# The last unit of a mixture-of-experts stage: weight blocks regrouped so that each block serves all four experts, and multiplied block by block

### What is the reference?

```python
N_GROUPS = 4; EXPERTS_PER_GROUP = 8; TOP_K_IN_GROUP = 2; EXPERT_HIDDEN = 256

def hier_moe(x, ...):
    ...  # a group per token, and two experts of it; gate is zero elsewhere
    for g in range(N_GROUPS):
        h = silu(einsum('td,edf->tef', t, w_gate[g])) * einsum('td,edf->tef', t, w_up[g])
        y = y + einsum('tef,efd->td', h * gate[:, g, :, None], w_down[g])

for l in range(2):
    mix = hybrid_mixer(x, ...)
    x = layer_norm(ALPHA * x + mix, ln1_g[l], ln1_b[l])
    moe = hier_moe(x, ...)
    x = layer_norm(ALPHA * x + moe, ln2_g[l], ln2_b[l])
```

### Which lines change?

For the last unit of each layer, the gate-and-up block number `part` now holds rows 256\*part to 256\*part+255 of all four experts, and TensorE waits for one block at a time, multiplies its part of the contraction for all four experts, and gives the block free. The two down blocks hold one half of the output columns each for all four experts. TensorE waits for the first, does down, sum and both shares of half 0, and then waits for the second and does the same with half 1. Each block of the last unit is now brought by four transfers of 512 KB (more where the slot is in pieces), where a gate-and-up block was one transfer and a down block two of 1 MB. VectorE takes the statistics of half 0 between the sum of unit 8 and the copy of the last down's half 1. On the host the down weights are stored with the column half ahead of the hidden index. The edits of the rarely taken overflow branch, which follow that order, are left out here.

```diff
@@ whole_experts
+                if n == NU - 1:
+                    for part in range(4):
+                        arrived(got[part][1])
+                        for kk in (2 * part, 2 * part + 1):
+                            for s in range(4):
+                                c = (j % 2) * 128 + s * m
+                                ins = g.matmul(ps[m * s:m * s + m, :], XS2[u % 2][:, kk, c:c + m], wv[part][2 * s + kk % 2], start=kk == 0, stop=kk == 7)
+                        ins.then_inc(*(full("sg", l, n) if part == 3 else up("pe")))
+                        finished(got[part][1])
+                    return
@@ down
-                for w, i in got:
-                    arrived(i)
+                last = n == NU - 1
+                if not last:
+                    for w, i in got:
+                        arrived(i)
                 g.wait_ge(*at("hd1", l, n))
                 for half in range(2):
+                    if last:
+                        arrived(got[half][1])
                     ps = high("ye2", l, n, half)
                     for f in range(2):
                         for s in range(128 // m):
-                            ins = g.matmul(ps[m * s:m * s + m, :], HD[n % 2][:, f, m * s:m * s + m], wd[s // 2][4 * (s % 2) + 2 * f + half],
-                                           start=f == 0, stop=f == 1)
+                            w = wd[half][2 * s + f] if last else wd[s // 2][4 * (s % 2) + (2 * half + f if x else 2 * f + half)]
+                            ins = g.matmul(ps[m * s:m * s + m, :], HD[n % 2][:, f, m * s:m * s + m], w, start=f == 0, stop=f == 1)
                     ins.then_inc(*full("ye2", l, n, half))
-                for w, i in got:
-                    finished(i)
+                    if last:
+                        finished(got[half][1])
+                        group_sum(n, (half,))
+                        for ti in range(2):
+                            share_by_token(LAST_GROUP, ti, half).then_inc(*full("rt", l, ti, half))
+                if not last:
+                    for w, i in got:
+                        finished(i)
@@ end of experts_pe
-            group_sum(NU - 1)
-            for half in range(2):
-                for ti in range(2):
-                    share_by_token(LAST_GROUP, ti, half).then_inc(*full("rt", l, ti, half))
@@ norm_dve
-            for half in range(2):
-                for ti in range(2):
-                    full("rt", l, ti, half)
-                    for j in range(2):
-                        ins = v.bn_stats(BN[:, ti, 2 * half + j, :], bank("rt", l, ti, half)[:, j * 256:(j + 1) * 256])
-                    ins.then_inc(*out())
+            for ti in range(2):
+                full("rt", l, ti, 1)
+                for j in range(2):
+                    ins = v.bn_stats(BN[:, ti, 2 + j, :], bank("rt", l, ti, 1)[:, j * 256:(j + 1) * 256])
+                ins.then_inc(*out())
@@ experts_dve
+            def row_stats(half):
+                for ti in range(2):
+                    full("rt", l, ti, half)
+                    for j in range(2):
+                        ins = v.bn_stats(BN[:, ti, 2 * half + j, :], bank("rt", l, ti, half)[:, j * 256:(j + 1) * 256])
+                    ins.then_inc(*out())
@@ down, of VectorE
+                if p == NU - 1:
+                    row_stats(0)
                 full("ye2", l, p, 1)
@@ ranked, on the DMA queue
-                of, n, c = (of[part:part + 1], SLOT, 0) if kind == "gr" else (of[2 * part:2 * part + 2], SLOT // 2, SLOT)
+                if (group_, j) == UNITS[NU - 1]:
+                    n, c = SLOT // 4, (0 if kind == "gr" else SLOT) + part * SLOT // 4
+                elif kind == "gr":
+                    of, n, c = of[part:part + 1], SLOT, 0
+                else:
+                    of, n, c = of[2 * part:2 * part + 2], SLOT // 2, SLOT
@@ host
-         n["expert_w_down_2"][:, 1:].reshape(6, 8, 2, 128, 1024).transpose(0, 1, 3, 2, 4).reshape(6, 8, 128, 2048)], -1).astype(F)
+         n["expert_w_down_2"][:, 1:].reshape(6, 8, 2, 128, 2, 512).transpose(0, 1, 3, 4, 2, 5).reshape(6, 8, 128, 2048)], -1).astype(F)
```

More of the change, by code:

```diff
@@ L1657, in share_by_token, with group_sum @@
                                 start=False, stop=x == LAST_GROUP, skip_group_check=True)
-            def group_sum(p):
+            def group_sum(p, halves=(0, 1)):
                 x, n = UNITS[p]
@@ L1662, in group_sum @@
                 g.wait_ge(*at("hd", l, p))
-                for half in range(2):
+                for half in halves:
                     b = 2 * (x % 2) + half
@@ L1724, in overflow_pe @@
                 sig.stage = f"x{l}"
-                wv, wd = branch_ring(l).rearrange("p (k n) -> p k n", k=8), branch_ring(l)[:, 0:2048].rearrange("p (f n) -> p f n", f=2)
+                wv, wd = branch_ring(l).rearrange("p (k n) -> p k n", k=8), branch_ring(l)[:, 0:2048].rearrange("p (x c) -> p x c", c=128)
                 g.wait_ge(*at("xgo", l))
@@ L1744, in overflow_pe @@
                             g.wait_ge(*at("xrm", l, e, m - 3))
-                        group(PS[:, (2, 3, 7)[m % 3], 0:256], [(wd[:, f, m * 128:(m + 1) * 128], XHD[:, f, :]) for f in range(2)]) \
+                        group(PS[:, (2, 3, 7)[m % 3], 0:256], [(wd[:, 8 * f + m if e < 8 else 8 * (m // 4) + 4 * f + m % 4, :], XHD[:, f, :]) for f in range(2)]) \
                             .then_inc(*up("pe", "full", "xd", l, e, m))
```

### What did one profiled run look like?

The page is one execution under the profiler, slowest core; times in us unless marked ns, Lnnn a source line. Parts: engine busy times, 40 slices in busy tenths (PEclk is TensorE's granted clock), DMA queues, the critical chain, the costliest instruction groups (busy, mean ns, idle before and its releaser), DMA issues.

```text
span 1534.9 us, 18806 instructions
## 1 busy us (share of the span) xinstructions
PE 1289.7 (84%) x7664; PEld 733.9 (48%) x7664; DVE 480.8 (31%) x1156; ACT 296.0 (19%) x616; POOL 0.2 (0%) x4
## 2 busy tenths in 40 slices
PE   6999999966665655679999999965999999999568
PEld 4565788422221211147868744421478687443214
DVE  5225473101010200013676442210237754322102
ACT  2422211100000000021322322200123333122002
POOL 0000000000000000000000000000000000000000
PEclk9999999978787788889999999986999999999779
DMA  9476279999999999997414579999945135999995
GB/s 402 176 261 233 110 297 415 376 427 426 428 428 428 427 427 430 427 427 319 171 49 165 215 321 372 402 425 418 421 194 219 41 125 220 362 373 422 422 419 221
DMA packets 44286, 492.77 MB, mean 321 GB/s; under 512 B 4896, under 2 KB 5280, under 8 KB 13088
## 3 DMA queue, kind: packets, MB, share of 16 engines
q1 hardware_dynamic: 44048, 491.32, 77.8%
q10 hardware_dynamic: 144, 0.13, 0.0%
HBM read 490.39 MB, written 1.05 MB: 320 GB/s over the span
## 4 chain that ended last, share of the span: by engine, by line
PE 65%; DMA 28%; DVE 5%; issue 1%; ACT 1%; SPq 0%; DVEq 0%
PE PS L675 21%; DMA A<-ring_d 20%; DMA A<-ranked_d 7%; PE PS L1602 7%; PE PS L1035 4%; PE PS L1629 4%; PE PS L1446 4%; PE PS L1585 4%; PE PS L680 3%; PE PS L1567 2%; PE PS L1670 2%; PE PS L980 2%; PE PS L1383 1%; PE PS L747 1%; PE PS L1656 1%
## 5 line engine op out<-in xcount | busy, mean ns | idle before, releaser
L675 PE MATMUL PS<-A 128*128 128x256 f32 (+4 forms) x1552 | 362.1, 390 | 4.4 <-DVE A L2092 1.0
L1035 PE MATMUL PS<-A 128*32 128x512 f32 x1472 | 221.6, 738 | 132.7 <-DMA A<-ring_d 132.3
L675 PEld LDWEIGHTS PS<-A 128*128 128x128 f32 x1552 | 271.6, 193 | 86.7 <-issue 52.1
L1035 PEld LDWEIGHTS PS<-A 128*32 128x32 f32 x1472 | 49.6, 122 | 293.8 <-issue 231.7
L1602 PE MATMUL PS<-A 128*32 128x512 f32 (+1 forms) x768 | 111.9, 667 | 67.3 <-DMA A<-ranked_d 66.6
L2157 DVE TENSOR_TENSOR A<-A,PS 128x512 f32<-128x512 f32 x8 | 5.5, 688 | 317.9 <-PE PS L1035 317.9
L1602 PEld LDWEIGHTS PS<-A 128*32 128x32 f32 (+1 forms) x768 | 32.3, 126 | 136.8 <-issue 135.9
L1629 PE MATMUL PS<-A 128*32 128x512 f32 (+1 forms) x512 | 80.3, 596 | 1.5 <-issue 1.4
L2661 DVE TENSOR_TENSOR A<-A,PS 128x256 f32<-128x256 f32 x22 | 9.3, 421 | 220.0 <-ACT A L3216 220.0
L680 PE MATMUL PS<-A 128*128 128x128 f32 (+1 forms) x396 | 59.0, 280 | 10.8 <-DVE A L2157 7.1
L680 PEld LDWEIGHTS PS<-A 128*128 128x128 f32 (+1 forms) x396 | 45.7, 145 | 46.0 <-issue 26.5
(11 more groups left out here) (396 smaller groups left out, 1284.9 us busy)
## 6 DMA issues: line engine op xcount, KB each, us to landing
A<-ring_d SPq DMA_DIRECT2D x151, 2048.0 KB, 26.0
A<-ranked_d SPq DMA_DIRECT2D x44, 2048.0 KB, 14.4
A<-ranked_d SPq DMA_DIRECT2D x40, 1024.0 KB, 22.5
A<-ranked_d SPq DMA_DIRECT2D x16, 512.0 KB, 20.5
A<-ranked_d SPq DMA_DIRECT2D x8, 768.0 KB, 18.4
A<-ring_d SPq DMA_DIRECT2D x8, 512.0 KB, 10.3
A<-ring_d SPq DMA_DIRECT2D x5, 768.0 KB, 9.9
A<-ring_d SPq DMA_DIRECT2D x2, 1312.0 KB, 28.7
```

The costliest lines, as they stand in the source:

```text
L675: ins = g.matmul(out, l, r, start=n == 0, stop=n == len(pairs) - 1)
L1035: ins = g.matmul(ps[32 * e:32 * e + 32, :], rows_of(kk, e), wv[4 * (kk % 2) + e], start=kk == 0, stop=kk == 7)
```

### How long did it take before?

| | |
|---|---|
| median of three runs | 1540.24 us |
| profiled execution, its own time | 1536.73 us |
| its span | 1534.9 us |
| TensorE matmuls busy | 1289.7 us, 84% |
| VectorE, ScalarE busy | 480.8 us (31%), 296.0 us (19%) |
| the chain that ended last | PE 65%, DMA 28%, DVE 5% |
| of it, DMA of `ring_d` and of `ranked_d` | 20% and 7% |
| of it, PE L1602 (gate and up, groups 1 and 2), L1629 (down) | 7% and 4% |
| mean granted TensorE clock | 0.931 of full |

### What did the forecast say?

The prediction took the weight stream to set the pace at each layer's end, with the last unit's halves in series behind it. A loss of 3.3 us per layer gave 1540.2 + 6.6 = 1546.8 us, range 1540 to 1553.

### Did it help?

The kernel now needs 0.85% more time.

The changed kernel takes 1553.8 us (median of 4 runs, 1552.3 to 1554.95) against 1538.95 us for the kernel before (4 runs). The ratio is 1.0085, with a 95% interval from 1.0063 to 1.0108: slower by about 13 us by the ratio (14.9 by the two medians). The forecast was 1546.8 us, and the measured median lies 0.8 us above the top of its range, 1553 us. The profiled execution took 1552.3 us.

A forecast was written before the change was run, and what follows sets the result against it.

The forecast's parts named there:

- The stream sets the pace ahead of the last down: Layer end: some 6 us of TensorE time won on gate and up are stopped by the landings of the down blocks.
- The forecast's estimates for the kernel before: Down blocks at 425 GB/s, 4.93 us each: units 8, 9 and 10 in at 1496.2, 1506.1 and 1515.9 us.
- The halves in series: Last down to end of shares: each half about 6.2 us, one behind the other, 12.4 us instead of 9.10.
- The copies and handovers: In each half, between down and sum and between sum and shares: 0.85 us each, the copies estimated.
- TensorE's own work: In each half of the last unit: down 1.8 us, sum 1.0 us, shares 1.7 us.
- Starting 0.7 us earlier: Last down of each layer begins 0.7 us sooner, so the shares end only 2.6 us later than before.
- the low clock: Down of unit 8, now behind idleness, may run its first part at the lower clock: about 1 us.
- the small transfers: Four-way transfers of the last unit's blocks may cost the weight stream some tenths of a us.
- The sum: All terms together at each layer's end: a loss of 3.3 us for each layer.
- the first layer's loss: The mixer between the layers has no saturated stream, so what the first layer loses is passed on to the end.
- Its likeliest case: Whole kernel: time within 0.5% of the kernel before, chance 0.53, against 0.42 slower and 0.05 faster.
- The strongest case against the forecast: Down blocks of units 8 and 9 land early, TensorE carries its 6 us through: about 3 us saved per layer, 1534 us.

### Why the forecast had the direction and not the size

**The main cause.** The change loses about 13 us, and the larger part of them, 8.1 us by the traces and 9.5 by an experiment, because its last down is written half by half: TensorE does down, sum and two shares of one half of the columns, and begins the next half only then. Between these steps it must wait for ScalarE or VectorE to copy from PSUM, and the other half's products no longer fill those waits. From the start of the last down to the end of the last share the kernel before took 9.10 us in each layer and the changed one 13.1 and 14.8 us. With that order put back (and VectorE's statistics with it), and everything else of the change kept, the stretch took 9.03 us and the kernel 1544.04 us instead of 1553.8; its ratio to the kernel before fell from 1.0085 to 1.0023. Most of the rest is a down of unit 8 that ran at the lower clock, as told below.

**The stream sets the pace ahead of the last down: right.** The forecast said that time won on gate and up ends at the landings of the down blocks. Down of unit 8 began 40.2 and 40.3 us behind gate and up of unit 9, where it had been 40.1 and 40.6, although only 1.92 us of gate and up were left after the last block (second layer) instead of 8.48. The 6 us became 6.15 us of waiting there, and 4.53 in the first layer, where the last part of gate and up and the sum behind it ran slower themselves. The landings confirm it: the second block of unit 8 was in at 1504.49 us and down began at 1504.58. The forecast's estimates for the kernel before, 1496.2, 1506.1 and 1515.9 us for the blocks of units 8, 9 and 10, meet landings of 1496.29, 1506.23 and 1516.26 us in its trace.

**The halves in series: right, and a little too small.** The forecast took 6.2 us for each half, 12.4 in all. A half took 6.49 us in the second layer (1526.19 to 1532.68), and two at the full clock 13.1. The copies and handovers were sized well: 0.85 us each in the forecast, and from the end of one product to the start of the next they took 0.82 (1528.09 to 1528.91) and 0.67 us in the first half and 0.86 and 0.77 in the second. TensorE's own work was sized too short. The forecast had 1.8 us for down, 1.0 for the sum and 1.7 for the shares, about half of what both halves took together in the kernel before; measured were 1.90, 1.11 and 1.98 us. So two short groups cost more than one long group of the same work: the shares took 3.46 us in one piece and 1.98 us for each half at the same full clock.

**Starting 0.7 us earlier: wrong.** The forecast let TensorE reach the last down 0.7 us sooner than before. It came 1.5 and 1.8 us later. That is the step that failed most, and it failed on the clock. The forecast gave the low clock about 1 us and the small transfers some tenths, and didn't take even these in full: with 2.6 us for the serial halves and the earlier start its terms add up to 3.6 us and some tenths, and it took 3.3. Down of unit 8 took 5.78 and 6.41 us instead of 3.57, 2.2 and 2.8 us more, behind 4.5 and 6.15 us of idleness; in the second layer its first 3.4 us had a granted clock of 0.50. From there to the last down the kernel before had only 0.7 us of idleness to take this up. With five unread products in that gap down of unit 8 took 3.64 us at a clock of 1.00, and in the second layer the last down began 59.6 us behind gate and up of unit 9, 0.5 us sooner than in the kernel before: the earlier start was there to be had at the full clock. (In the first layer of that run the blocks themselves came later, and it began 1.3 us later than before.) With gate and up left whole, so that TensorE was busy until down 8, that down took 3.57 us and the kernel 1550.77 us. The page "TensorE: Matmul & The Clock Gate" of the Trainium skill, in its section on HAM oscillation, describes this pattern, a wait for DMA that throttles TensorE so that the next piece starts slow. The trace agrees, with a clock of 0.50 behind 6.15 us of waiting.

**A second low-clock stretch that the forecast didn't have.** In the profiled execution of the change the last shares of the second layer took 3.63 us instead of 1.98, and the window around them shows a clock of 0.54, after work of 1 to 4 us at a time with gaps of 0.7 to 0.9 us between. Neither of the two other kernels with halves in series (gate and up left whole, and the gap filled) showed it: 2.00 us each. It is 1.65 us of this one execution, and whether the other executions had it is open.

**The transfers.** While the 512 KB transfers were under way the stream ran at 405 GB/s, and at 422 GB/s in the kernel before. That is 4% for some 20 us, an estimated 0.8 us; counted from gate and up of unit 9, the second block of unit 8 landed 0.5 us later in the first layer and 0.2 us in the second. The page "DMA: Bandwidth & Descriptors" of the Trainium skill, in its section on bandwidth, advises to batch transfers to 1 MiB or more in order to get 75% or more of the peak. Here the measurement decides: transfers of 512 KB, many of them queued, kept 96% of the rate of the larger ones. With only the block contents changed the kernel took 1542.45 us against 1540.39, a ratio of 1.0011 (0.9994 to 1.0028).

**The sum.** The forecast was 3.3 us a layer; the traces show 5.5 and 7.5. Of these 13.0 us, 8.1 are the serial halves (4.03 in each layer), 1.65 the slow last shares, and 3.3 the later start of the last down. That the first layer's loss goes on in full to the end was right: the stretch between the layers changed by only 0.6 us. (The slices with the DMA at 1, 3 and 5 tenths, given above as beginning at about 1150 us, lie from about 1190 to 1305 us. The mixer has no saturated stream there all the same.) The direction came out by the forecast's own mechanism. Its likeliest case, at 0.53, was a change within 0.5%; what was measured, 0.85% slower, had 0.42.

The strongest case against the forecast, that the down blocks of units 8 and 9 would be in well before they are used and the 6 us carried through, did not happen: TensorE stood idle for those of unit 8 (4.5 and 6.15 us), and with the gap filled, and so at the full clock, it waited 0.4 us more for those of unit 9.

### What carries over to other kernels?

Work that can be done as its data lands gains by the split only if what comes behind it isn't waiting for later data of the same saturated stream; look for the next landing, not the next instruction. When a chain of product, copy, product, copy, product is cut in two, keep the halves interleaved, so that one half's copies lie under the other's products: in series each copy and each handover shows. And time taken away from TensorE just ahead of a wait can be paid for in the clock of the work behind the wait.

### What did the runs show of the hardware that wasn't expected?

- The 16 products of a down (32 records) took 3.57 us behind busy time, 5.78 us behind 4.5 us of idleness and 6.2 to 6.5 us behind 6.2 us of it.
- Gaps of 3.1 us gave both: the eight products for one gate-and-up block (16 records) took 1.92 us behind one in the second layer, and 2.98 us in the first. In the changed kernel with the gap filled they took 3.35 us behind 3.12 us.
- A stream with its DMA engines busy throughout moved 4% less with transfers of 512 KB (rows of 4 KB) than with those of 1 and 2 MB (405 and 422 GB/s, DMA share 1.02 in both).
- 4.3 us of matmuls that nobody reads, put into a wait, cost nothing measurable, and shortened what followed by 2.1 and 2.8 us.
